# Samples' local attention: two of the four turned key groups of a large part are copied out by VectorE

## The edit

In a large part ScalarE copies groups 0 and 2 (bank 4) and VectorE groups 1 and 3 (bank 5). VectorE's new copy stands directly ahead of its old one, at the same place of its list. TensorE waits for VectorE's count before group 3 instead of ScalarE's, and the counts follow. The small part is as it was.

```diff
--- before.py
+++ after.py
@@ -182,17 +182,22 @@
 def keys_begun(n):
 
     b, part = n // 3, n % 3
-    return 7 * b + 3 * part + max(0, b - 1 - (part == 0))
+    return 5 * b + 2 * part + max(0, b - 1 - (part == 0))
 
 
 def keys_done(n):
 
-    return keys_begun(n) + (1 if n % 3 == 2 else 3)
+    return keys_begun(n) + (1 if n % 3 == 2 else 2)
+
+
+def copied_by_vector(n):
+
+    return 5 * ((n + 1) // 3) + 2 * ((n + 1) % 3)
 
 
 def share_done(b):
 
-    return 7 * min(b + 2, NB) + (3 if b + 2 < NB else 0) + b + 1
+    return 5 * min(b + 2, NB) + (2 if b + 2 < NB else 0) + b + 1
 
 
 def a_step(r):
@@ -1390,11 +1395,11 @@
                         between()
                     if part == 2:
                         if c % 2 == 0:
-                            pe.wait_ge(S["kt_dve" if c else "sw_act"], n if c else keys_done(n - 1))
+                            pe.wait_ge(S["kt_dve" if c else "sw_act"], copied_by_vector(n - 1) if c else keys_done(n - 1))
                     elif c >= 2:
-                        pe.wait_ge(S["sw_act"], keys_begun(n) + c - 1)
+                        pe.wait_ge(S["kt_dve" if c == 3 else "sw_act"], (copied_by_vector(n - 1) if c == 3 else keys_begun(n)) + 1)
                     elif n:
-                        pe.wait_ge(S["sw_act" if c == 0 else "kt_dve"], keys_done(n - 1) if c == 0 else n)
+                        pe.wait_ge(S["sw_act" if c == 0 else "kt_dve"], keys_done(n - 1) if c == 0 else copied_by_vector(n - 1))
                     for t in range(SW_PARTS[part]):
                         bank, at = (4 + c // 2, 2 * P * (c % 2)) if part == 2 else (4 + c % 2, 0)
                         q = tr(ps[:, bank, at + t * P:at + t * P + P], Kw[:, 4 * part + t, c * P:c * P + P])
@@ -1432,7 +1437,7 @@
 
                         pe.wait_ge(S["sw_masked"], b)
                     pe.wait_ge(S["sw_act"], keys_done(n))
-                    pe.wait_ge(S["kt_dve"], n + 1)
+                    pe.wait_ge(S["kt_dve"], copied_by_vector(n))
                     kt, nt = KTw[n % 2], SW_PARTS[part]
                     tail = lambda c, a: kt[:, c, 0:nt * P].rearrange("p (t k) -> p t k", t=nt)[:, :, a:P]
                     o = lambda c, bank, at, w: ps[32 * c:32 * c + 2 * TS, bank, at:at + w]
@@ -2092,7 +2097,7 @@
                             act.wait_ge(S["sw_mm"], n - 1)
                         act.activation(KTw[n % 2][:, 0:2, 0:w], ps[:, 4, :].rearrange("p (c k) -> p c k", c=2), ACT.Copy).then_inc(S["sw_act"], 1)
                         return
-                    for c in range(3):
+                    for c in (0, 2):
                         act.wait_ge(S["kt_T"], 4 * n + c + 1)
                         if n >= 2:
 
@@ -2873,6 +2878,11 @@
 
             def window_keys_out(n):
                 w = P * SW_PARTS[n % 3]
+                if n % 3 < 2:
+                    dve.wait_ge(S["kt_T"], 4 * n + 2)
+                    if n >= 2:
+                        dve.wait_ge(S["sw_mm"], n - 1)
+                    dve.tensor_copy(KTw[n % 2][:, 1, 0:w], ps[:, 5, 0:w]).then_inc(S["kt_dve"], 1)
                 dve.wait_ge(S["kt_T"], 4 * n + 4)
                 if n >= 2:
 
```

## The program it belongs to

```python
DILATED_GROUPS = ((128, 1), (512, 4), (2048, 16))        # (window, dilation)
for g, (win, dil) in enumerate(DILATED_GROUPS):
    idx = rows[:, None] - dil * jnp.arange(win // dil + 1)[None, :]
    kg, vg = k_all[:, idx], v_all[:, idx]
    s = jnp.einsum('bqhd,bqjhd->bqhj', qb[:, :, g], kg) * scale
    lse = jax.nn.logsumexp(s, axis=-1)
    outs.append(jnp.einsum('bqhj,bqjhd->bqhd', jnp.exp(s - lse[..., None]), vg))
    lses.append(lse)
o = jnp.sum(jax.nn.softmax(jnp.stack(lses), axis=0)[..., None] * jnp.stack(outs), axis=0)
```

## Baseline

| | |
|---|---|
| time, median of 3 runs | 2440.1 us (2438.43 to 2441.88) |
| time of the profiled execution | 2438.24 us |
| span in its profile | 2436.4 us |
| granted TensorE clock, mean | 0.999 |
| TensorE matmul busy | 2397.1 us (98%) |
| VectorE busy | 1303.7 us (54%) |
| ScalarE busy | 563.0 us (23%) |
| the chain that ended last | TensorE 93%, VectorE 2%, ScalarE 2%, DMA 2%, issue 1% |

### Profiler output for the unedited kernel

One profiled execution on the slowest core, in us unless ns is written; L12 is line 12 of the kernel. 1 busy time (PEld: TensorE's weight loads), 2 busy tenths in 40 slices (PEclk: granted clock), 3 DMA queues, 4 the chain that ended last, 5 costly groups with the idle time before them and its releaser, 6 DMA issues.

```text
span 2436.4 us, 57381 instructions
## 1 busy us (share of the span) xinstructions
PE 2397.1 (98%) x25348; PEld 2015.3 (83%) x25348; DVE 1303.7 (54%) x2825; ACT 563.0 (23%) x1237; POOL 67.8 (3%) x92
## 2 busy tenths in 40 slices
PE   8999999999999999999999999999999999999998
PEld 7999966766767778999999999667667677799998
DVE  5663554455543563766376635544555336556654
ACT  2110231133532232111021102311344223231111
POOL 0000000000000110000000000000000002000000
PEclk9999999999999999999999999999999999999999
DMA  8767663233997554666857586622539875536774
GB/s 279 240 190 233 220 241 112 72 127 143 394 361 245 163 205 139 207 208 216 254 179 239 175 261 217 234 72 72 187 136 408 328 233 183 202 105 221 238 213 155
DMA packets 260871, 505.89 MB, mean 208 GB/s; under 512 B 9808, under 2 KB 198736, under 8 KB 245648
## 3 DMA queue, kind: packets, MB, share of 16 engines
q1 hardware_dynamic: 251920, 330.77, 41.0%
q0 software_dynamic: 8704, 171.45, 19.6%
HBM read 491.89 MB, written 140.85 MB: 260 GB/s over the span
## 4 chain that ended last, share of the span: by engine, by line
PE 93%; DVE 2%; ACT 2%; DMA 2%; issue 1%; PEld 1%; SPq 0%; POOL 0%; DVEq 0%; POOLq 0%; ACTq 0%
PE ps L811 87%; PE ps L814 6%; DMA ring<-in_w_in_dram 1%; PEld ps L811 1%; DVE reg L2276 0%; ACT reg L2014 0%; DMA ring<-in_cache_mla_krope_dram,pidx 0%; DMA ring<-in_f_wu_dram 0%; ACT reg L2100 0%; DVE reg L2350 0%; ACT big L2100 0%; DVE x L2268 0%; DVE ring L2809 0%; DVE big L2737 0%; ACT big L1825 0%
## 5 line engine op out<-in xcount | busy, mean ns | idle before, releaser
L811 PE MATMUL ps<-reg 128*128 128x160 f32 (+11 forms) x4648 | 500.6, 290 | 1.6 <-DVE reg L2355 1.6
L811 PEld LDWEIGHTS ps<-reg 128*128 128x128 f32 (+5 forms) x4648 | 442.1, 161 | 32.2 <-issue 22.5
L811 PE MATMUL ps<-reg,ring 128*128 128x160 f32 (+2 forms) x3072 | 455.6, 305 | 0.0
L811 PE MATMUL ps<-h,ring 128*128 128x320 f32 (+3 forms) x2016 | 441.2, 373 | 10.6 <-DMA ring<-in_f_wu_dram 8.5
L811 PEld LDWEIGHTS ps<-reg,ring 128*128 128x128 f32 (+1 forms) x3072 | 426.3, 189 | 11.3 <-issue 0.7
L811 PEld LDWEIGHTS ps<-h,ring 128*128 128x128 f32 (+2 forms) x2016 | 323.1, 189 | 93.6 <-issue 20.6
L811 PE MATMUL ps<-ring,h 64*64 64x512 f32 (+5 forms) x2816 | 249.7, 429 | 7.5 <-ACT reg L2014 2.8
L811 PE MATMUL ps<-big,ring 128*128 128x160 f32 (+2 forms) x1824 | 199.7, 279 | 0.5
L811 PEld LDWEIGHTS ps<-big,ring 128*128 128x128 f32 (+2 forms) x1824 | 188.9, 171 | 13.2 <-issue 7.0
L811 PEld LDWEIGHTS ps<-ring,h 64*64 64x64 f32 (+2 forms) x2816 | 120.4, 136 | 65.1 <-issue 47.4
L811 PE MATMUL ps<-big,reg 32*64 32x256 f32 (+8 forms) x2144 | 128.0, 346 | 1.8 <-issue 1.8
(11 more groups left out here) (341 smaller groups left out, 2654.4 us busy)
## 6 DMA issues: line engine op xcount, KB each, us to landing
out_o_swa_k_s_dram<-in_cache_swa_k_dram POOLq DMA_DIRECT2D x16, 4080.0 KB, 16.1
out_o_swa_v_s_dram<-in_cache_swa_v_dram POOLq DMA_DIRECT2D x16, 4080.0 KB, 15.5
ring<-in_w_in_dram SPq DMA_DIRECT2D x30, 2048.0 KB, 8.9
ring<-in_f_wd_dram SPq DMA_DIRECT2D x32, 1408.0 KB, 7.0
ring<-in_f_wg_dram SPq DMA_DIRECT2D x42, 1024.0 KB, 5.8
ring<-in_f_wu_dram SPq DMA_DIRECT2D x42, 1024.0 KB, 8.9
big<-in_cache_swa_k_dram SPq DMA_DIRECT2D x32, 1024.0 KB, 8.2
ring<-in_cache_swa_v_dram SPq DMA_DIRECT2D x32, 1024.0 KB, 8.5
```

The source lines that it names most:

```text
L811: return pe.matmul(out, lhsT, rhs, start=first, stop=last, skip_group_check=True)
```

## Forecast, written ahead of the run

TensorE was taken to bound this stretch, so any wait before group 3 lengthens the run. Six samples by 1.9 plus 1.2 is 12.6 us a layer, 25 us for two: 2465 us, range 2459 to 2470.

## On the chip

The kernel now needs 1.2% more time.

| | before | after |
|---|---|---|
| time, median | 2439.26 us (4 runs) | 2469.43 us (4 runs, 2467.95 to 2470.55) |
| ratio of the times | | 1.0119, 95% interval 1.0108 to 1.0131 |
| span of the profiled execution | 2436.4 us | 2466.2 us |
| granted TensorE clock in it, mean | 0.999 | 0.998 |
| VectorE busy / ScalarE busy | 1303.7 / 563.0 us | 1325.6 / 546.9 us |

The change costs 30 us. The page of the changed kernel: busy time by engine, and the chain that ended last.

What follows compares the result with a forecast made beforehand.

Steps and rivals of the forecast that it cites:

- Step 1: Second large parts of samples 2 to 7: VectorE's late copy before group 3 makes the scores begin 1.9 us later each.
- Step 2: Second part of sample 1, without older shares: the copy ends at 613.32, the scores begin 1.2 us later.
- Step 3: First parts: VectorE is idle, its 0.69 us copy ends about when ScalarE's second one did: no change.
- Step 4: TensorE behind the wait before group 3: what follows just moves, and its next waits hide nothing.
- The two ways out that the prediction named: Later DMA waits shrink: slightly less; VectorE reaches the copy in time: about 2439 us (chance within 0.2%: 0.04).

## Looking back

### Why the prediction was right

Forecast was 2465 us (2459 to 2470); 2469.43 us was measured, from 2439.26 us. The mechanism was right and the size 4 us short. The measured time lies only 0.6 us inside the range, and one of the four runs (2470.55 us) above it: part of the loss is the clock, which the sum did not have.

**The cause.** The change makes TensorE wait, before it turns group 3 of a second large part, for a copy that VectorE cannot start until it has done the mask and the copies of shares. TensorE had no slack there, so it stands still for up to 1.71 us per sample and layer; the stretches in which this happens grew by 25.8 of the 30 us. Three runs show that it is the place in VectorE's list: with the even split in first parts only, the kernel took 2441.9 us, with it in second parts only 2472.8 us, and with the new copy moved ahead of the copies of shares, all else as changed, 2449.2 us. A fourth, with every copy on its old engine and only a wait for VectorE's last copy of shares added, took 2455.4 us: 16 us lost with no copy moved, at a mean clock of 0.999.

**VectorE did not take the copy out of turn.** Group 1 had been turned by 668.75 us in the sample read (eight turns, 1.04 us from 667.71), but its copy started at 670.62 us, right behind the copy of shares ahead of it. The Trainium skill's page "PSUM — Partial Sum Buffer", section "Engine vs sequencer instructions", says that VectorE's queue is strictly first in, first out; the trace agrees.

**Step 1, samples 2 to 7 lose 1.9 us each: right.** The stretch from the scores of one sample's second part to those of the next sample's first part grew by 1.98 us in the steady samples 3 to 7 (1.94 us with only second parts split) and by 1.85 us in sample 2. VectorE's old copy at the same place of its list had run without an idle gap ahead of it, and the new one, put directly ahead of it, started where the old one had: right behind the last copy of shares.

**Step 2, sample 1 loses 1.2 us, having only the mask ahead of the copy: right**, 1.25 us.

**Step 3, first parts do not change: missed by a little.** With only first parts split, they cost 0.10 us each, 1.6 us for 16; in the changed kernel, beside the second parts, the rows leave 0.04 us each (1.98 less 1.94). The two engines work side by side, but VectorE starts 0.5 us after ScalarE and takes 0.69 us, together 1.19 us, while ScalarE alone had done its two copies in 1.09 us, less than twice its 0.60 us. The Trainium skill's page "ScalarE: Activation LUTs", section "What ACT_TABLE_LOAD costs", puts the overlap of back-to-back activations at about 93 ns; the trace of the kernel before has 2 x 0.60 - 1.09 = 0.11 us, which is near it.

**Step 4, what follows only moves: missed, by a term that the sum did not have.** Behind two of the waits the granted clock fell to its lower level (0.56 and 0.57 over some 4 us); TensorE had stood still for 1.71 us just before, and in the one read it had done nothing but turns in the 5.2 us before the next scores (from 650.60 us). The same matmuls then took 2.15 instead of 1.33 us, 3.2 us in all in the profiled run, whose mean clock is 0.998; the other three runs of the changed kernel had 0.996 and took 1.4 to 2.6 us more. The Trainium skill's page "TensorE: Matmul & The Clock Gate", section "What's actually happening", has the clock gated by how busy TensorE has been recently; the runs here fit that, with a mean clock of 0.995 to 0.997 with only second parts split, where most of the waits were 1.77 us, and 0.999 in the two kernels whose waits were 1.41 us at most. They do not show why two waits out of fourteen brought it and the others did not.

**The two ways out that the prediction named.** Later DMA waits did not shrink: the longest, TensorE's for a feed-forward weight, was 8.5 us before and 8.7 us after. VectorE reaching the new copy in time, which would have left the time as it was, did not happen in any second part but the first sample's, which has no mask ahead of it.

**The sum.** Waits 25.8 us (forecast: 25), clock 3.2 us (forecast: nothing), together 29.0 of the 29.8 us between the profiled spans.

### What to carry to other kernels

Handing a copy from one engine to another moves it into the other's list, and the busy shares do not tell what that costs (ScalarE 23% and VectorE 54% over the span; 52% and 55% from 600 to 690 us). What counts is what stands ahead of the copy there at that moment: read the start of the neighbouring instruction on the receiving engine and whether it had an idle gap ahead of it. If the matmul engine waits for the copy and has no slack, the rest of that list becomes its critical path. Add something for the clock when waits of this length come with every sample: behind two of fourteen it fell here, for 1.6 us each.

### What the runs showed of the hardware

Waits of 1.6 to 2.0 us, one with every sample of about 14.5 us, were followed by a lower granted clock in some samples and not in others: two drops of some 4 us in the profile of the changed kernel, four in that of the kernel with only second parts split. That last profile has a fifth drop behind a pause of 2.13 us at another place. Waits of 0.95 to 1.41 us, as often, were followed by none in the profiled run, and the mean clock of all four runs was 0.999. Two ScalarE copies from PSUM of 128x512 back to back took 1.09 us and a single one 0.60 us, so splitting two such copies over two engines saved nothing when the second engine took 0.69 us and could start only 0.5 us later.
